# A state-space scan over pairs of time steps: phases turned by DMA, the direct term as a matmul, output matmuls in the middle of a unit

## The edit

The scan now takes two time steps in one: 256 double steps with the squared magnitude, the odd and even steps of the input being multiplied by B and by B times the step factor. Eight tiles of two pairs replace sixteen single pairs. u is kept with even and odd steps in two halves; DMA moves 32-row pieces so that both halves of a pair of groups lie on the rows that one matmul reads, and moves the result back after ScalarE has copied it out of its bank. The skip term and the product of C and B within a double step are one 128 x 128 matrix per tile ("direct"), added by a matmul in the bank where the output products are summed. These matmuls take plain float32 operands instead of high and low parts. The phase table of a tile is made from two short tables (16 by 16) by six VectorE operations in the tile's turn; the DRAM tables, and the steps that grew them in the attention stage, are gone. The setup of B, C and the direct matrices stands between attention-output units. Output products come at the middle of every even unit; the GELU of the last quarter is behind the third tile of the state-space gate instead of the second. Lines with "..." between them are left out; of the removed scan and table steps only the calls are shown.

```diff
     @block.sync
-            def load_e(j):
+            def turn_u(T):
+                i, a = T // 2, T % 2
+                if T >= 2:
+                    sp.wait_ge(bu_done, T - 1)
                 else:
                     sp.wait_ge(tile_done, TILE0["merge0"])
-                sp.dma_start(e_tab[:, j % 2, :, :], e_dram[j]).then_inc(e_loaded[j % 2], 16)
+                for b in range(2):
+                    for par_ in range(2):
+                        sp.dma_start(u_turn[64 * b + 32 * par_:64 * b + 32 * par_ + 32, T % 2, :],
+                                     uT[64 * a + 32 * b:64 * a + 32 * b + 32, i, par_ * HALVES:(par_ + 1) * HALVES]
+                                     ).then_inc(u_moved[T % 2], 16)
...
     @block.tensor
-            for i in range(6):
+            for i in range(3):
                 attout(u0 + i, i)
             pe.wait_ge(ssm_w_ready, 1)
             for r in range(2):
                 for q in range(QUADS):
-                    nc.tensor.transpose(pair_bank[r][:, q * P:(q + 1) * P],
-                                        b_blk[:, r, q, :, :, :].rearrange("p a b c -> p (a b c)"), ident[:, :])
-                    last = nc.tensor.transpose(turn_bank[r][:, q * P:(q + 1) * P], c_nat[:, r, q, :], ident[:, :])
+                    last = nc.tensor.transpose(sum_bank[r][:, q * P:(q + 1) * P], c_nat[:, r, q, :], ident[:, :])
             last.then_inc(ssm_w_turned, 1)
-            for i in (6, 7):
+            for i in (3, 4):
                 attout(u0 + i, i)
-            def y_of(j):
-                q, jj = j // 4, j % 4
...
+            def bu_of(T):
+                if T == 0:
+                    pe.wait_ge(b_w_done, 2)
+                    pe.wait_ge(direct_ready, 1)
+                else:
+                    pe.wait_ge(bu_used, T)
+                if T >= 2:
+                    pe.wait_ge(y_copied, T - 1)
+                pe.wait_ge(u_moved[T % 2], 64 * (T // 2 + 1))
+                into = [bank[:, :] for bank in (pair_bank, turn_bank)[T % 2]]
+                for r, b in ((0, 0), (0, 1), (1, 0), (1, 1)):
+                    rows = slice(64 * b, 64 * b + 64)
+                    last = nc.tensor.matmul(into[b][:, r * HALVES:(r + 1) * HALVES], b_w[rows, r, T, :], u_turn[rows, T % 2, :],
+                                            start=True, stop=True)
+                    last.then_inc(bu_part, 1)
+                nc.tensor.matmul(sum_bank[T % 2][:, 0:HALVES], direct[:, T, :], u_turn[:, T % 2, :], start=True, stop=False
+                                 ).then_inc(bu_done, 1)
+            def y_of(T):
...
+            def y_of(T):
+                pe.wait_ge(x_ready, T + 1)
                 for r in range(2):
+                    for b in range(2):
+                        for par_ in range(2):
+                            cols_ = slice(64 * b + 32 * par_, 64 * b + 32 * par_ + 32)
+                            last = nc.tensor.matmul(sum_bank[T % 2][cols_, 0:HALVES], (c_lam, c_w)[par_][:, r, 2 * T + b, :],
+                                                    x_ri[:, r, b, par_:par_ + HALVES], start=False, stop=(r == 1))
+                            if r == 1:
+                                last.then_inc(y_done, 1)
             for n in range(PAIRS + QUADS):
                 name, i = ("merge0", n) if n < PAIRS else ("ssmgate", n - PAIRS)
-                    bu_of(n - 1)
+                if n % 2 == 1 and n // 2 < TILES:
+                    bu_of(n // 2)
                 project(name, h_hi, h_lo, KD)(UNIT0[name] + i, i,
-                                              lambda k: y_of(n - 3) if k == KD // 4 and n % 2 == 1 and 3 <= n <= PAIRS + 1 else None)
+                                              lambda k: y_of(n // 2 - 1) if k == KD // 2 and n % 2 == 0 and 1 <= n // 2 <= TILES else None)
             sh, sl = [s_hi[:, k, :] for k in range(4)], [s_lo[:, k, :] for k in range(4)]
...
     @block.scalar
-                    if s <= len(E_LEVELS) * E_EARLY:
-                        e_point(s)
...
-                if i < PAIRS - E_EARLY:
-                    store_e(E_EARLY + i)
-                if i == 11:
+                if i == 6:
                     act.wait_ge(ssm_w_turned, 1)
...
+            def y_out(T):
+                i, a = T // 2, T % 2
+                act.wait_ge(y_done, 4 * T + 4)
+                if T >= 2:
+                    act.wait_ge(y_moved[T % 2], 64 * (T // 2))
+                nc.scalar.activation(y_raw[:, T % 2, :], sum_bank[T % 2][:, 0:HALVES], ACT.Copy).then_inc(y_copied, 1)
+                act.wait_ge(y_copied, T + 1)
+                for b in range(2):
+                    for par_ in range(2):
+                        act.dma_start(uT[64 * a + 32 * b:64 * a + 32 * b + 32, i, par_ * HALVES:(par_ + 1) * HALVES],
+                                      y_raw[64 * b + 32 * par_:64 * b + 32 * par_ + 32, T % 2, :]).then_inc(y_moved[T % 2], 16)
...
             for j in range(KD):
                 t = TILE0["merge0"] + j
                 high_through(UNIT0["merge0"] + j + 2)
+                if j % 2 == 0 and j >= 2:
+                    y_out(j // 2 - 1)
...
             high_through(UNIT0["ssmgate"] + 2)
-            act.wait_ge(x_ready, PAIRS)
+            act.wait_ge(bu_done, TILES)
+            act.wait_ge(bu_part, 4 * TILES)
             for i in range(QUADS):
                 t = TILE0["ssmgate"] + i
-                copy_tile(t, gate_s[:, i, :], stream_bank[t % 2][:, :], ACT.Silu)
-                if i == 1:
+                if i == 0:
+                    y_out(TILES - 1)
+                copy_tile(t, gate_s[:, i, :].rearrange("p (s k) -> p k s", s=2), stream_bank[t % 2][:, :].rearrange("p (k s) -> p k s", s=2),
+                          ACT.Silu)
+                if i == 2:
                     gelu(QUADS - 1)
                 high_through(UNIT0["ssmgate"] + i + 2)
...
     @block.vector
             low_through(UNIT0["u"] + 5)
-            e_whole(E_EARLY)
-            e_whole(E_EARLY + 1)
-            for i in (0, 1, 2):
-                low_through(UNIT0["attout"] + i + 2)
-                e_whole(E_EARLY + 2 * i + 2)
-                e_whole(E_EARLY + 2 * i + 3)
+            def spread(col, n_):
+                return col.unsqueeze(2).to_broadcast([P, PAIRS, n_])
...
             dve.wait_ge(bc_loaded, 9 * 16)
-            t_b = b_blk[:, 0, :, :, 0:1, :].rearrange("p q a b c -> p (q a b) c")
+            t_b = b_blk[:, 0, :, 0, 0, :]
             for r, op in ((0, ALU.subtract), (1, ALU.add)):
                 tt(b_bar[:, r, :, :], b_raw[:, r, :, :], spread(p_(CR), GCH), ALU.mult)
                 tt(t_b, b_raw[:, 1 - r, :, :], spread(p_(CI), GCH), ALU.mult)
                 tt(b_bar[:, r, :, :], b_bar[:, r, :, :], t_b, op)
+            for r, op in ((0, ALU.subtract), (1, ALU.add)):
+                tt(b_lam[:, r, :, :], b_bar[:, r, :, :], spread(p_(LBR), GCH), ALU.mult)
+                tt(t_b, b_bar[:, 1 - r, :, :], spread(p_(LBI), GCH), ALU.mult)
+                tt(b_lam[:, r, :, :], b_lam[:, r, :, :], t_b, op)
             for r in range(2):
-                for g in range(2):
-                    dst = b_blk[:, r, :, :, g:g + 1, :].rearrange("p q a b c -> p (q a b) c")
-                    link(v.tensor_scalar(dst, b_bar[:, r, :, :], cols[:, 2 + g:3 + g], None, ALU.mult))
+                for par_, b_ in ((0, b_lam), (1, b_bar)):
+                    for g in range(2):
+                        link(v.tensor_scalar(b_blk[:, r, :, par_, g, :], b_[:, r, :, :], cols[:, 2 + g:3 + g], None, ALU.mult))
+                link(v.tensor_copy(b_own[:, r, :, :, :], b_blk[:, r, :, 1, :, :]))
+            low_through(UNIT0["attout"] + 2)
             par_b = parity[:, :].unsqueeze(1).to_broadcast([P, QUADS, P])
             link(v.tensor_tensor(c_nat[:, 0, :, :], c_nat[:, 0, :, :], par_b, ALU.mult))
-            v.tensor_tensor(c_nat[:, 1, :, :], c_nat[:, 1, :, :], par_b, ALU.mult).then_inc(ssm_w_ready, 1)
+            last = v.tensor_tensor(c_nat[:, 1, :, :], c_nat[:, 1, :, :], par_b, ALU.mult)
+            last.then_inc(ssm_w_ready, 1)
+            dve.wait_ge(ssm_w_ready, 1)
+            tt(p_(AR), p_(MAG), p_(MAG), ALU.mult)
...
+            def make_e(T):
...
+                gr, gi = (g.unsqueeze(3).to_broadcast([P, 2, BASE, BASE]) for g in rough)
+                v.tensor_tensor(cells(p0), fr, gr, ALU.mult)
+                a = mark(v.tensor_tensor(cells(p1), fi, gi, ALU.mult))
+                v.tensor_tensor(cells(p2), fr, gi, ALU.mult)
+                b = mark(v.tensor_tensor(cells(p3), fi, gr, ALU.mult))
+                dve.wait_ge(v_step, a)
+                v.tensor_tensor(er, p0, p1, ALU.subtract)
+                dve.wait_ge(v_step, b)
+                return mark(v.tensor_tensor(ei, p2, p3, ALU.add))
...
+            for T in range(TILES):
+                n = 2 * T + 1
+                br, bi = (wide[1 + T % 2][:, :, r * HALVES:(r + 1) * HALVES] for r in range(2))
+                dve.wait_ge(v_step, made)
```

(186 more changed lines are left out.)

150 lines of the change are left out of this document (24 added, 126 removed).

## The program it belongs to

```python
bu_re = einsum("blgc,gpc->blgp", ug, bb_re); bu_im = einsum("blgc,gpc->blgp", ug, bb_im)
_, _, x_re, x_im = lax.associative_scan(s5_combine, (lb_re, lb_im, bu_re, bu_im), axis=1)   # x[t] = lb * x[t-1] + bu[t]
y = einsum("blgp,gcp->blgc", x_re, c_re) - einsum("blgp,gcp->blgc", x_im, c_im) + d_skip * ug
s = gelu(y); s = s * sigmoid(s @ w_glu + b_glu); y_b = (s * silu(ssm_gate)) @ w_ssm_out
gates = sigmoid(merge + b_merge); mixed = gates[0] * y_a + gates[1] * y_b
out = rms_norm(x + mixed @ w_out, g_final)
```

## Baseline

| what | before |
|---|---|
| time, median of 3 | 1187.76 us |
| the profiled execution: time, span | 1186.81 us, 1185.0 us |
| TensorE busy, VectorE busy, ScalarE busy | 1158.0 us (98%), 752.5 us (64%), 403.4 us (34%) |
| granted TensorE clock, mean | 0.998 of full |
| 620 to 680 us (scan units): TensorE, VectorE busy of 60 us | 60.00, 59.54 |
| TensorE idle in the attention stage, by its list of waits: ScalarE copy of the turned probabilities, VectorE probabilities | 1.6 us, 1.1 us |
| attention-output stage: last of the small loads of B, C and the mask issued, median time to landing | 445.51 us, 2.6 us |
| attention-output stage: copy of tile 3 (end of the second unit) begins | 458.03 us |

### Its profile

One profiled execution on the slowest core, in us unless ns is written; L12 is line 12 of the kernel. 1 busy time (PEld: TensorE's weight loads), 2 busy tenths in 40 slices (PEclk: granted clock), 3 DMA queues, 4 the chain that ended last, 5 costly groups with the idle time before them and its releaser, 6 DMA issues.

```text
span 1185.0 us, 13271 instructions
## 1 busy us (share of the span) xinstructions
PE 1158.0 (98%) x5357; PEld 949.8 (80%) x5357; DVE 752.5 (64%) x1317; ACT 403.4 (34%) x526; POOL 11.8 (1%) x12
## 2 busy tenths in 40 slices
PE   5999999999999999999999999999999999999997
PEld 4999888888777788887777777788888888887886
DVE  5887568999777778628999999443133343423324
ACT  7423243332376543332222323233222223313114
POOL 3000000000000000000000000000000000000000
PEclk9999999999999999999999999999999999999999
DMA  7444323223332237443433443332443343245223
GB/s 248 107 107 108 106 72 101 77 76 103 98 115 90 72 98 216 131 137 110 139 107 107 137 130 90 106 103 76 107 107 87 92 107 104 77 169 219 78 101 142
DMA packets 171885, 134.86 MB, mean 114 GB/s; under 512 B 10968, under 2 KB 158768, under 8 KB 170672
## 3 DMA queue, kind: packets, MB, share of 16 engines
q1 hardware_dynamic: 162912, 124.73, 36.1%
q10 hardware_dynamic: 8912, 9.29, 2.2%
HBM read 121.42 MB, written 12.58 MB: 113 GB/s over the span
## 4 chain that ended last, share of the span: by engine, by line
PE 83%; DVE 13%; DMA 1%; ACT 1%; issue 1%; SPq 0%; DVEq 0%; ACTq 0%
PE bank L405 21%; PE bank L407 20%; PE bank L406 20%; PE bank L655 5%; PE bank L657 5%; PE bank L656 5%; DVE w_lo L992 3%; DVE score L1097 2%; DVE small L1096 2%; PE bank L557 1%; PE bank L597 1%; PE bank L538 1%; DVE score L1085 1%; DMA xt<-in_x 1%; PE bank L547 1%
## 5 line engine op out<-in xcount | busy, mean ns | idle before, releaser
L405 PE MATMUL bank<-act_hi,w_hi 128*128 128x512 f32 (+1 forms) x1088 | 422.5, 388 | 2.6 <-DVE w_lo L992 2.6
L406 PE MATMUL bank<-act_lo,w_hi 128*128 128x512 f32 (+1 forms) x1088 | 416.9, 383 | 0.0
L407 PE MATMUL bank<-act_hi,w_lo 128*128 128x512 f32 (+1 forms) x1088 | 416.9, 383 | 0.0
L992 DVE TENSOR_TENSOR w_lo<-w_raw,w_hi 128x2048 fp32r<-128x2048 f32 x96 | 219.6, 2288 | 177.9 <-ACT w_hi L703 177.0
L703 ACT ACTIVATE w_hi<-w_raw 128x2048 fp32r<-128x2048 f32 (+1 forms) x97 | 184.8, 1905 | 184.1 <-DMA w_raw<-in_w_out 104.9
L405 PEld LDWEIGHTS bank<-act_hi,w_hi 128*128 128x128 f32 x1088 | 204.4, 188 | 48.5 <-issue 9.6
L407 PEld LDWEIGHTS bank<-act_hi,w_lo 128*128 128x128 f32 x1088 | 204.3, 188 | 38.5
L406 PEld LDWEIGHTS bank<-act_lo,w_hi 128*128 128x128 f32 x1088 | 204.5, 188 | 34.7
L655 PE MATMUL bank<-w_hi,act_hi 128*128 128x512 f32 x192 | 74.7, 389 | 0.0
L656 PE MATMUL bank<-w_lo,act_hi 128*128 128x512 f32 x192 | 74.7, 389 | 0.0
L657 PE MATMUL bank<-w_hi,act_lo 128*128 128x512 f32 x192 | 74.7, 389 | 0.0
(11 more groups left out here) (249 smaller groups left out, 1300.9 us busy)
## 6 DMA issues: line engine op xcount, KB each, us to landing
w_raw<-in_w_in SPq DMA_DIRECT2D x68, 1024.0 KB, 5.6
w_raw<-in_w_out SPq DMA_DIRECT2D x16, 1024.0 KB, 5.5
e_tables<-e_made ACTq DMA_DIRECT2D x16, 512.0 KB, 2.9
w_raw<-in_w_att_out SPq DMA_DIRECT2D x8, 1024.0 KB, 5.9
e_tab<-e_tables SPq DMA_DIRECT2D x16, 512.0 KB, 6.5
xt<-in_x SPq DMA_DIRECT2D x4, 1024.0 KB, 8.1
w_raw<-in_w_ssm_out SPq DMA_DIRECT2D x4, 1024.0 KB, 5.0
res<-in_x SPq DMA_DIRECT2D x4, 1024.0 KB, 11.7
```

Of the source, the lines that this page charges most:

```text
L405: nc.tensor.matmul(out_ap, wh, x_hi[k], start=(j == 0), stop=False)
L406: nc.tensor.matmul(out_ap, wh, x_lo[k], start=False, stop=False)
L407: last = nc.tensor.matmul(out_ap, wl, x_hi[k], start=False, stop=(j == n - 1))
L992: v.tensor_tensor(w_lo[:, u % SLOTS, :], w_raw[:, u % SLOTS, :], w_hi[:, u % SLOTS, :].bitcast(F32), ALU.subtract).then_inc(split_done, 1)
```

## Measured

The edit hardly moved the run time (+0.43%).

The changed kernel takes 1192.81 us (median of five, 1192.39 to 1193.49) beside 1187.77 us for the kernel before on the same chip: +5.0 us, ratio 1.0043 with a 95% interval of 1.003 to 1.0056.

What follows compares the result with a forecast made beforehand. TensorE, 98% busy, was taken to set the time. Scan -4, attention -2, setup +3 and +2, tail +6 summed to +5 us: 1192.5 us, range 1184 to 1199; faster 0.14, within 0.2% 0.22, slower 0.64.

Steps and rivals of the forecast that it cites:

- the last GELU's new place: Tail: the fourth gate unit's low part waits for the late GELU's split, so TensorE stands about 6 us.
- the chain (tile copy, GELU, split, low part): Tail: 6.7 us from tile to low part, before during unit three, now starting when unit three ends.
- Scan: Scan units: shorter output and input product records gain 0.5 us per tile, 4 us over eight.
- the strongest way to the other side: Four column groups overlap and attention gives back 5 us; scan and attention save 15 us, time 1184; faster given 0.14.
- The forecast's 0.5 us a tile: Scan: about 3.9 us per two steps before, against about 1.84 us output and 1.5 us input products with direct term.
- turns and products: Setup: eight more turns and sixteen records of C by B add about 3 us to TensorE.
- a late low part: Setup: B work delays the third attention-output unit's low part to near 460, unit could begin at 458; 2 us lost.
- Attention: Attention stage: table steps leave VectorE and ScalarE, a gain of about 2 us.
- the two waits that the forecast counted on: Attention stage: TensorE waits 2.7 us there for the table steps' results on VectorE and ScalarE.
- VectorE's 88 us: Scan units: VectorE is full (59.5 of 60 us) but ends no wait of TensorE, whose own stream counts.

## Afterwards

### Why the prediction was right, and which of its terms were off

The forecast was +5 us (1192.5), made of five terms. Measured were 1192.81 us beside 1187.77 us. The direction, the mechanism and the largest term were right; that the sum fits so closely is partly luck, since two terms were too small on opposite sides.

- **Main cause: the last GELU's new place, forecast +6 us, measured +9.3 us.** The changed kernel runs the last GELU after the third state-space gate tile, and VectorE makes the low part of the fourth unit's weights only after it has split that GELU's result. TensorE therefore stands 6.5 us at the start of the fourth unit. With the GELU put back alone the kernel took 1183.4 us, with the GELU left late but the low part made ahead of the split 1184.2 us, and the kernel before with only the GELU moved took 1196.7 us, all beside 1187.9 us for the kernel before. The forecast had the chain (tile copy, GELU, split, low part) and its length. It left out what the wait does to the matmuls behind it: the granted clock is 0.5 for the first 5.3 us of the unit, whose matmuls then start 0.43 us apart, and the unit takes 13.56 us instead of 10.88, which is 2.7 us more. The clock page of the Trainium skill (TensorE: Matmul & The Clock Gate, Part 1) names two levels, 1.2 and 2.4 GHz; as an estimate from its figure, 512 columns at the lower one take 0.427 us, and the trace agrees: eleven of the unit's matmuls in a row started 0.43 us apart.
- **Scan, forecast -4 us, measured -7.45 us.** The forecast took the output products of a tile to last about as long as before, two column groups at a time, and named four at a time as the strongest way to the other side. The trace shows four: sixteen records of 256 columns hold TensorE's stream 1.00 us a tile, where eight of 512 columns held it 1.84 us. The input products with the direct term give 0.18 us more. The mis-sized term is the output products' 0.84 us a tile, put at next to nothing. The forecast's 0.5 us a tile also does not follow from its own rows: on equal terms they give 0.1 us (1.84 and 1.59 us before, about 1.84 and 1.5 after), and 0.5 comes out only if the slower matmuls beside the products are counted before and not after, while the trace still has them after (0.34 us from 633.99 to the next start, instead of 0.23). The tiling page of the Trainium skill (TensorEngine Tiling (Array Packing), Tiling Modes) lists four independent tiles for 128 x 32 and says that they can run in parallel; the trace agrees, with four records that start within 0.02 us of each other. Before, two records of 512 columns started together every 0.43 us; after, four of 256 columns every 0.22 us. So by an estimate from these starts the whole 0.84 us comes from four at a time; no run measured it apart, since issuing the sixteen in another order left them four at a time.
- **Setup, forecast +3 us for turns and products and +2 us for a late low part, measured +2.7 and +2.3 us.** Right. With the low part of the third attention-output unit made before VectorE's work on B, TensorE's wait of 1.9 us there vanished and the unit's first tile ended 2.2 us sooner. The +2.7 us is read from the ends of tiles; no run tested it apart.
- **Attention, forecast -2 us, measured -1.65 us.** Near enough in size: the two waits that the forecast counted on, 2.7 us in all, shrank to 1.5 us and did not vanish. Where the other 0.45 us comes from is open, and no run tested the stage apart. The stretch before it differs by +0.8 us, and runs with the same code there differ from each other by up to 1.6 us.
- **VectorE's 88 us** less work bought nothing in the scan units, as the forecast said: before the change VectorE was 99% busy there but ended no wait of TensorE. The part that came out of the attention stage is in the term above.

In a sum: -1.65 + 2.3 + 2.7 - 7.45 + 9.3 + 0.8 = +6.0 us in the profiled executions, +5.0 us in the medians. Without the GELU's move the new scan is a gain: 1183.4 us, 0.4% under the kernel before.

### What to carry to other kernels

When a step is moved in one engine's program, look on the other engines for what stands behind the steps that wait for it: here one line on ScalarE held back a weight on VectorE and through it TensorE, while the moved step itself was in no hurry. A wait of the engine that sets the time is dearer than its length if the clock falls behind it, so price the unit after the wait too. And judge an off-path saving by the waits that it ends, not by its busy time.

### What the runs showed that was not expected

- After waits of 6.0 to 6.5 us TensorE ran at a granted clock of 0.5 at first: in four executions of that unit the slow matmuls, 0.43 us apart, were eight to fourteen in number and cost 1.9 to 3.0 us. A wait of 1.91 us in the changed kernel left the clock at 1.00, and one of 2.17 us at the same place in another run was followed, 1 us after TensorE had resumed, by eight matmuls at 0.43 us (granted clock 0.51 from 459.8 to 463.2). So the cost of a short wait differed between executions of the same stretch.
- Sixteen float32 records over four column groups went four at a time in either order of issue (1.00 and 1.01 us).
- ScalarE's copy of a gate tile that writes even and odd columns to two halves took 1.10 us instead of 0.60 us; the sixteen copies of the state-space output that put the two halves back in the order of time took 0.62 to 0.64 us. In the tail the gate copy is part of the chain (1.05 us), which fits the longer wait of the changed kernel (6.47 us against 6.02 us with the GELU moved alone).
